# A decoder block with 32 experts: the per-layer projection moved into the weight stream, another last stage, and gate blocks in three fp32r passes

## Chip, core and metric

The kernel runs on one core of a Trainium2 chip. The metric is device time in microseconds (us) of one launch; three runs of the kernel before took 1187.55 to 1190.87 us, the median is 1190.28. A further execution was recorded by the hardware profiler; the rows below come from it.

## The reference

One block works on 256 tokens of width 1024, all in float32:

- `xn = rmsnorm(h)`, one input projection to q, k, v (8 heads of 64), forget logits, a convolution input and two branch gates.
- Branch A: causal attention with a cumulative forget bias, then a product with `w_attn_out`. Branch C: a gated linear unit, a causal depthwise convolution of width 31, LayerNorm, swish, a product with `w_conv_out`. `h += (sigmoid(g_a) * A + sigmoid(g_c) * C) @ w_o`.
- `h += MoE(rmsnorm(h))`: a router picks 4 of 32 experts for a token; an expert is a clamped gated unit of three 1024x1024 matrices (gate, up, down) with biases.
- `h += sigmoid(rmsnorm(h) @ w_ple_gate) * (p @ w_ple_proj)`, and a last `rmsnorm`.

The weights of the experts are 32 x 12 MB, nearly all of the 438 MB that the kernel reads.

## The kernel before, in words

Each engine has one program written out by hand in its own order; semaphores join them. SP issues nearly all transfers into one DMA queue, in program order, and a wait on SP holds back every transfer behind it.

**Front.** The input projection runs in 18 blocks of 256 columns (`BLOCKS`): ten for the convolution input, q, k and v, and eight gate blocks (`FIRST_GATE` = 10 and on). The weights of block n lie in `ring_low[n % 8]`. Blocks 1 to 9 are computed in three fp32r products (high x high, high x low, low x high): ScalarE copies the block to fp32r (`high_part`, into `w_parts_r`, which lies over `wide`), VectorE subtracts (`low_part`, into `ring_parts`, which lies over `ring_low`), and TensorE's `project` (L659) makes 48 matmuls. Block 0 and the gate blocks are plain float32: 16 matmuls, recorded as 32. Each of the eight attention units has one gate block ahead of its scores on TensorE; VectorE's `softmax` and `TAPS_UNIT` = 11 steps of the convolution (L1227, 124 steps in all) belong to a unit. LayerNorm's statistics and its application stand in units 5 and 6.

**Between.** `branch` A and `branch` C (L760), `project_out` (L780), the router (L798), ranks. VectorE's merges of the branches alternate with steps that split the experts' biases into bf16 parts (L1362 to L1372); the first of them waits for the six bias transfers. SP loads `w_o` into `wide` (L492) once block 9 is done, then the branches' matrices, the six pieces of expert 0 where their places come free, the biases after `silu_ready` (L506). `ple_project` (L806) computes `p @ w_ple_proj` here and in the first pass, where TensorE would otherwise wait; `start_sums` (L857) puts `gatesT @ b_down` into the four accumulator banks at the end of the first pass.

**Stream.** A matrix is two pieces of 2 MB, so an expert has six, and the ring holds six. `load_chunks` asks for a piece of expert i when TensorE has used that piece of expert i-1. For one expert TensorE does the gate product, the up product (`pe_expand`, L332), the sum of the expert before (`pe_combine`, L363), the next expert's gather (L299), transposes (L340) and the down product (`pe_down`, L353). `kept_gate` names gate pieces that are loaded early into places that are free by then, so that the stream skips them: half of the gate matrix of expert 30 and half of that of expert 31. `over_passes` runs the first pass, a loop over pairs of experts, and the last experts written out.

**Last stage.** After the experts each engine reads a flag and branches (`overflow`) over a loop for experts with more than 64 tokens. Then the gate matrix `w_ple_gate` comes in four pieces of 1 MB; ScalarE makes the high parts (L1117), GpSimd and VectorE the low parts (`gate_low`, L136). TensorE turns the tokens (L790) and multiplies in three passes (L927) into five column pieces; sigmoid, product, sum, square and scaling follow piece by piece.

Of the kernel before, what the change touches and what calls it, by code (L numbers as in the profile page):

```python
# [19 lines left out]
ALU = mybir.AluOpType  # L20
# [11 lines left out]
def build_block(nc, x, p, norm_mix, w_in, b_forget, w_attn_out, conv_w, conv_b, conv_ln_g, conv_ln_b,  # L32
# [39 lines left out]
    with ExitStack() as ctx:  # L72
# [59 lines left out]
        def gate_low(eng, ops, c, tiles, done):  # L132

            eng.wait_ge(s["pg_high"], c + 1)
            cols = slice(tiles[0] * D, (tiles[-1] + 1) * D)
            ops.tensor_tensor(gate_part(c, 1)[:, cols], ring_low[:, c, cols], gate_part(c, 0)[:, cols],  # L136
                              ALU.subtract).then_inc(s[done], 1)
# [43 lines left out]
        w_proj_sb = view(wide, 4096, 6144, "p (k n) -> p k n", k=KP)  # L181
# [11 lines left out]
        kept_gate = {E - 2: [(0, 2, reg_d[:, 0:2048]), (2, 1, reg_f[:, 512:1536]), (3, 1, wide[:, 7168:8192])],  # L193
                     E - 1: [(0, 4, reg_e[:, 0:4096])]}
# [42 lines left out]
        def tap(j, m):  # L237
# [6 lines left out]
        ple_bank = [[bank[4], bank[5]], [bank[0], bank[1]]]  # L244
# [15 lines left out]
        names = """pg_high pg_low_p pg_low_v x_high x_low w_high w_low consts params_turned params_ready sumsq mean_sq rstd normed x_turned hnT_ready  # L260
# [3 lines left out]
            branch_a branch_c merge_step merged wo_tiles wo_done h_mid first_rows  # L264
# [11 lines left out]
        N_CONST = 22  # L276
        N_PARAM = 7
# [81 lines left out]
        def pe_combine_tile(pe, i, b, t):  # L359

            pe.wait_ge(s["y_ready"], i + 1)
            for n in range(2):
                last = nc.tensor.matmul(acc_bank[t][n][:, :], selT[n * 64:(n + 1) * 64, b, t * P:(t + 1) * P],  # L363
                                        y_sb[n * 64:(n + 1) * 64, :], start=False, stop=True,
                                        skip_group_check=True)
            return last

        def pe_combine(pe, i, b):
            pe_combine_tile(pe, i, b, 0)
            pe_combine_tile(pe, i, b, 1).then_inc(s["combined"], 1)  # L370
# [60 lines left out]
        def over_passes(eng, first, body, last, pairs=E // 2 - 1):  # L431

            first()
            with eng.Fori(0, pairs) as pair:
                body(pair * 2 + 1, pair * 2 + 1, 1)
                body(pair * 2 + 2, pair * 2 + 2, 0)
            last()

        def overflow(eng, body, end=None):
# [3 lines left out]
            with eng.If(n > SLOTS):  # L443
                with eng.Fori(0, E) as e:
                    for chunk in range(1, CHUNKS):
                        body(e * (CHUNKS - 1) + (E + chunk - 1), e, chunk)
                if end:
                    end()
            with eng.Else():
                pass  # L450
# [5 lines left out]
        def _(sp):  # L456
# [32 lines left out]
            sp.wait_ge(s["block_done"], FIRST_GATE)  # L489
# [4 lines left out]
            for slot, src, got in ((AO_SLOT, w_attn_out, ao_dma), (CO_SLOT, w_conv_out, co_dma)):  # L494
                sp.wait_ge(s["block_done"], FRONT + slot + 2)
                sp.dma_start(ring_low[:, slot:slot + 2, :].rearrange("p s (k n) -> p (s k) n", n=D),
                             src[0].rearrange("(k p) n -> p k n", p=P)).then_inc(got, 16)
# [9 lines left out]
            for c in [1, 2]:  # L507
# [3 lines left out]
                if c == CO_SLOT // 2:  # L511
# [4 lines left out]
            sp.wait_ge(s["wo_tiles"], 1)  # L516
            sp.dma_start(w_proj_sb, w_ple_proj[0].rearrange("(k p) n -> p k n", p=P)).then_inc(proj_dma, 16)
            places_free = {E - 2: [("bias_ready", 1), ("cum_parts", 3), ("wo_done", NT)],
                           E - 1: [("wo_done", NT)]}
            for e, pieces in kept_gate.items():  # L520
                for (first_tile, tiles, place), (done, count) in zip(pieces, places_free[e]):
                    sp.wait_ge(s[done], count)
                    c, r = divmod(first_tile, GROUP)
                    rows = w_gate[0, e, c * ROWS:(c + 1) * ROWS, :].rearrange("(p k) n -> p k n", p=P)
                    sp.dma_start(place.rearrange("p (k n) -> p k n", n=D), rows[:, r:r + tiles, :]
                                 ).then_inc(kept_dma, 16)
            with sp.Fori(1, E - 2) as i:
                load_chunks(sp, i, i)
            for i in kept_gate:
                load_chunks(sp, i, i, kept_chunks[i])  # L530
            overflow(sp, lambda i, e, chunk: load_chunks(sp, i, e),
                     lambda: sp.wait_ge(s["chunk_used"], E * CHUNKS * RING))
# [18 lines left out]
        def _(pool):  # L551
# [47 lines left out]
            for c in range(PLE_CHUNKS):  # L599
                gate_low(pool, nc.gpsimd, c, (0,) if c else (0, 1), "pg_low_p")  # L600
# [5 lines left out]
        def _(pe):  # L606
# [28 lines left out]
            def project(n):  # L635
# [8 lines left out]
                if 0 < n < FIRST_GATE:  # L644
# [93 lines left out]
            for u in range(8):  # L738
# [8 lines left out]
                if u == 5:  # L747
                    conv_to_tokens()
            conv_to_channels()
# [18 lines left out]
            branch(4, 0, attn_sb, ao_dma, "attn_ready", (2, 4, 6, 8), "branch_a")  # L768
            pe.wait_ge(s["block_out"], NB)
# [33 lines left out]
            def ple_project(t, steps):  # L803

                for n, k in steps:
# [767 lines left out]
```

## Time and profile before

| | us |
|---|---|
| profiled execution, device time | 1188.16 |
| its span, first to last instruction | 1186.0 |
| TensorE busy (matmul) | 1086.0 |
| VectorE, ScalarE, GpSimd busy | 289.4, 168.5, 24.3 |
| share of the chain that ended last: DMA, TensorE | 54%, 41% |
| mean granted TensorE clock, share of full speed | 0.995 |
| read from memory | 438.17 MB, 370 GB/s over the span |

The chain of waits goes back from the last instruction, at each step to what released it. A row of it is a stretch in which one kind of work was that step; a matmul row counts weight loads too. In the timelines "[... <- X]" is the engine's idle time ahead of the row and what ended it. Matmuls are pipelined, so neighbouring rows overlap by a little. A granted clock of 1.00 is 2.4 GHz, 0.50 is 1.2 GHz.

### The profile page before, as it was taken

The page shows a single profiled execution, that of the slowest core. Times are in us where ns is not written, and L with a number is a line of the kernel's source. Part 1 is how long each engine was busy: PE and PEld are TensorE (multiplying, and loading weights), DVE is VectorE, ACT ScalarE, POOL GpSimd, SP SyncE. Part 2 cuts the span into 40 slices and gives each one's busy share as a digit, 9 for nine tenths or more (in the row PEclk, how much of TensorE's full clock was granted, in tenths as well). Part 3 has the DMA queues.
Part 4 walks back from the last instruction along what each step waited for, and adds up shares of the span by engine and source line. Part 5 has one row for each costly group of instructions (what it writes and reads, how often), then busy time and mean ns, then how long its engine had stood idle before and what let it go on. Part 6 is the DMA issues. An engine that isn't in the chain of part 4 may idle for free.

```text
span 1186.0 us, 15708 instructions
## 1 busy us (share of the span) xinstructions
PE 1086.0 (92%) x6598; PEld 509.8 (43%) x6598; DVE 289.4 (24%) x584; ACT 168.5 (14%) x337; POOL 24.3 (2%) x39
## 2 busy tenths in 40 slices
PE   8999999999999888888888888888888888889987
PEld 6987785433433333333333333333333333333336
DVE  5986244511111111111111111111111111111136
ACT  5412221200110000000000000000000000000133
POOL 2000000000000000000000000000000000000031
PEclk9999999999999999999999999999999999999998
DMA  9774362799999999999999999999999999999950
GB/s 299 246 273 162 130 248 83 287 396 424 429 428 429 429 428 429 428 429 427 430 427 430 426 431 427 429 428 429 429 429 428 428 429 427 430 427 429 427 246 36
DMA packets 52671, 439.62 MB, mean 371 GB/s; under 512 B 5003, under 2 KB 23971, under 8 KB 27556
## 3 DMA queue, kind: packets, MB, share of 16 engines
q1 hardware_dynamic: 52356, 438.19, 88.9%
q10 hardware_dynamic: 288, 1.05, 0.2%
q8 instruction: 20, 0.33, 0.1%
q14 instruction: 7, 0.06, 0.0%
HBM read 438.17 MB, written 1.05 MB: 370 GB/s over the span
## 4 chain that ended last, share of the span: by engine, by line
DMA 54%; PE 41%; DVE 2%; issue 1%; ACT 1%; SPq 0%; POOL 0%; POOLq 0%; DVEq 0%
DMA ring_low<-in_w_up 54%; PE bank L332 16%; PE bank L659 10%; PE bank L353 4%; PE bank L760 2%; PE bank L780 2%; PE bank L299 1%; PE bank L363 1%; PE bank L927 1%; PE bank L690 1%; DMA reg_c<-in_conv_w 1%; PE bank L340 0%; PE bank L714 0%; ACT wide L421 0%; PE bank L857 0%
## 5 line engine op out<-in xcount | busy, mean ns | idle before, releaser
L332 PE MATMUL bank<-ring_low,wide 128*64 128x512 f32 x2016 | 455.5, 596 | 57.9 <-DMA ring_low<-in_w_up 54.7
L332 PEld LDWEIGHTS bank<-ring_low,wide 128*64 128x64 f32 x2016 | 137.9, 136 | 356.4 <-issue 235.8
L353 PE MATMUL bank<-ring_high,wide 128*64 128x512 f32 x1024 | 226.8, 595 | 21.3 <-ACT wide L421 21.3
L353 PEld LDWEIGHTS bank<-ring_high,wide 128*64 128x64 f32 x1024 | 70.7, 137 | 155.9 <-issue 127.9
L398 DVE TENSOR_SCALAR wide<-bank 128x512 f32<-128x512 f32 x32 | 22.1, 691 | 462.4 <-PE bank L332 462.4
L402 DVE TENSOR_SCALAR wide<-bank 128x512 f32<-128x512 f32 x32 | 22.1, 691 | 226.6 <-PE bank L332 226.6
L659 PE MATMUL bank<-hnT,ring_low 128*128 128x256 f32 x288 | 64.4, 382 | 0.8 <-DVE hnT L1182 0.8
L299 PEld LDWEIGHTS bank<-sel,wide 128*128 128x128 bf16 x1536 | 53.7, 118 | 24.8 <-issue 24.8
L363 PE MATMUL bank<-wide 64*128 64x512 f32 x256 | 63.9, 616 | 0.0
L415 ACT ACTIVATE wide<-bank 128x256 f32<-128x256 bf16 x32 | 12.3, 383 | 357.2 <-PE bank L309 357.2
L659 PEld LDWEIGHTS bank<-hnT,ring_low 128*128 128x128 f32 x288 | 54.0, 190 | 9.0 <-DVE hnT L1182 1.2
L299 PE MATMUL bank<-sel,wide 128*128 128x64 bf16 x1536 | 57.1, 198 | 0.4 <-DVE sel L386 0.4
L426 ACT ACTIVATE wide<-bank,gate_slot 128x512 f32<-128x512 f32 x32 | 22.0, 688 | 230.3 <-PE bank L353 230.3
L411 ACT ACTIVATE wide<-wide 128x512 f32<-128x512 f32 x32 | 20.2, 630 | 234.0 <-DVE wide L398 233.0
L1227 DVE SCALAR_TENSOR_TENSOR reg_d<-reg_d,params 128x256 f32<-128x256 f32 x120 | 48.5, 477 | 0.0
L659 PE MATMUL bank<-x_parts_r,w_parts_r 128*128 128x256 f32 x224 | 40.7, 284 | 0.0
L393 DVE TENSOR_TENSOR wide<-bank,params 128x512 f32<-128x512 f32 x32 | 22.1, 691 | 71.2 <-PE bank L309 70.9
L363 PEld LDWEIGHTS bank<-wide 64*128 64x128 f32 x256 | 21.9, 186 | 40.4 <-issue 39.8
L659 PEld LDWEIGHTS bank<-x_parts_r,w_parts_r 128*128 128x128 f32 x224 | 35.0, 192 | 0.5 <-issue 0.4
L136 POOL TENSOR_TENSOR ring_parts<-ring_low,ring_parts 128x1024 fp32r<-128x1024 f32 (+1 forms) x4 | 13.4, 3386 | 932.0 <-ACT ring_parts L1117 932.0
L659 PE MATMUL bank<-x_parts_r,ring_parts 128*128 128x256 f32 x112 | 31.7, 283 | 0.0
L780 PE MATMUL bank<-wide,reg_e 128*128 128x512 f32 x64 | 28.2, 594 | 0.0
(230 smaller groups left out, 694.0 us busy)
## 6 DMA issues: line engine op xcount, KB each, us to landing
ring_high<-in_w_down SPq DMA_DIRECT2D x64, 2048.0 KB, 21.8
ring_low<-in_w_up SPq DMA_DIRECT2D x64, 2048.0 KB, 25.6
ring_low<-in_w_gate SPq DMA_DIRECT2D x62, 2048.0 KB, 24.4
ring_low<-in_w_in SPq DMA_DIRECT2D x18, 1024.0 KB, 8.9
wide<-in_w_o SPq DMA_DIRECT2D x2, 2048.0 KB, 13.2
ring_low<-in_w_ple_gate SPq DMA_DIRECT2D x4, 1024.0 KB, 17.4
ring_low<-in_w_attn_out SPq DMA_DIRECT2D x1, 2048.0 KB, 7.9
ring_low<-in_w_conv_out SPq DMA_DIRECT2D x1, 2048.0 KB, 9.0
```

The costliest lines, as they stand in the source:

```text
L299: last = nc.tensor.matmul(bank_x[:, k * SLOTS:(k + 1) * SLOTS], x_parts[:, t, part, features(k)], sel[:, b, t, 0, :], start=n == 0, stop=n ...
L332: last = nc.tensor.matmul(dst[n * 64:(n + 1) * 64, :], xT[:, GROUP * c + kk, :], at[:, col + n * HALF:col + (n + 1) * HALF], start=False, ...
L353: last = nc.tensor.matmul(bank_y[n * 64:(n + 1) * 64, :], hT[:, k % 4, (k // 4) * 64:(k // 4 + 1) * 64], ring_slot(slot)[:, kk * D + n * H ...
L363: last = nc.tensor.matmul(acc_bank[t][n][:, :], selT[n * 64:(n + 1) * 64, b, t * P:(t + 1) * P], y_sb[n * 64:(n + 1) * 64, :], start=False ...
L393: nc.vector.tensor_tensor(xT, bank_x[:, :].rearrange("p (k s) -> p k s", k=KD), bcast(g_ffn, SLOTS), ALU.mult).then_inc(s["xT_ready"], 1)
L398: nc.vector.tensor_scalar(g_clip, bank_g[:, :], SWIGLU_LIMIT, None, ALU.min).then_inc(s["gclip_ready"], 1)
L402: nc.vector.tensor_scalar(u_clip, bank_u[:, :], SWIGLU_LIMIT, -SWIGLU_LIMIT, ALU.min, ALU.max).then_inc(s["uclip"], 1)
L426: nc.scalar.activation(y_sb, bank_y[:, :], ACT.Copy, scale=gate_slot[:, b:b + 1]).then_inc(s["y_ready"], 1)
L659: last = nc.tensor.matmul(dst[:, j * BLK:(j + 1) * BLK], a, b, start=k == 0 and q == 0, stop=k == KD - 1 and q == len(products) - 1)
L760: last = nc.tensor.matmul(bank[first_bank + m // 2][:, (m % 2) * T:(m % 2 + 1) * T], out_mat(mat)[:, k, m * P:(m + 1) * P], rows[:, k, :], ...
L780: last = nc.tensor.matmul(bank[4 + 2 * t + n][:, :], sig_a[:, k, t * P:(t + 1) * P], w_o_sb[:, k, n * HALF:(n + 1) * HALF], start=k == 0, ...
L1227: ins = nc.vector.scalar_tensor_tensor(out=conv[:, m, :], in0=z_pad[:, m, j:j + T], scalar=tap(j, m), in1=conv[:, m, :], op0=ALU.mult, op1 ...
```

## The change

- All gate blocks run in three fp32r passes. ScalarE's high parts of blocks 10 to 13 come in the first loop, those of 14 to 17 behind the read-out in units 0 to 3. VectorE subtracts block 10 ahead of the units and one block in each unit, between the row maximum and the scaling.
- Eight convolution steps in each unit instead of eleven, 66 ahead of them instead of 72. LayerNorm moves behind the last unit, the transposes back to channels behind branch A.
- `w_o` is loaded after the last gate block, ahead of expert 0's pieces.
- The projection of `p` moves into experts 15 to 19, the down biases into 17 to 20, the load of `w_ple_proj` behind expert 15's pieces; short dummy matmuls take their place in the router's stretch. Experts 13 to 20 are written out between two loops.
- Three gate pieces are kept instead of two, for experts 13, 14 and 16.
- The flag is read and the branch taken ahead of expert 31; last pass and tail are inside both arms. VectorE makes all four low parts of the gate matrix; in the arm that runs here ScalarE's first high part stands ahead of the last copy of y.

```
-        def gate_low(eng, ops, c, tiles, done):
...
+        def gate_low(dve, c):
+
+            dve.wait_ge(s["pg_high"], c + 1)
+            nc.vector.tensor_tensor(gate_part(c, 1), ring_low[:, c, :], gate_part(c, 0),
+                                    ALU.subtract).then_inc(s["pg_low"], 1)
...
-        w_proj_sb = view(wide, 4096, 6144, "p (k n) -> p k n", k=KP)
+        w_proj_sb = view(reg_d, 0, 2048, "p (k n) -> p k n", k=KP)
...
+        MID, MID_END, PLE_AT = 13, 20, 16
+        kept_gate = {MID: [(0, 2, hnT[:].rearrange("p k t -> p (k t)")), (2, 2, reg_b[:, 0:2048])],
+                     MID + 1: [(0, 2, reg_d[:, 0:2048]), (2, 1, reg_f[:, 512:1536]), (3, 1, wide[:, 7168:8192])],
+                     MID + 3: [(0, 4, reg_e[:, 0:4096])]}
...
+        def finish_passes(eng, body, last, tail, between=None, straight=None):
 
             eng.wait_ge(s["flag_ready"], 1)
             n = eng.value_load(flag[0:1, 0:1], min_val=0, max_val=T)
             with eng.If(n > SLOTS):
+                last()
...
             with eng.Else():
-                pass
+                if straight:
+                    straight()
+                else:
+                    last()
+                    tail()
...
-            sp.wait_ge(s["block_done"], FIRST_GATE)
+            for slot, src, got in ((AO_SLOT, w_attn_out, ao_dma), (CO_SLOT, w_conv_out, co_dma)):
+                sp.wait_ge(s["block_done"], FRONT + slot + 2)
...
+            sp.wait_ge(s["block_done"], NB)
             for half in range(2):
                 rows = slice(half * 4, half * 4 + 4)
                 sp.dma_start(w_o_sb[:, rows, :], w_o[0].rearrange("(k p) n -> p k n", p=P)[:, rows, :]
                              ).then_inc(wo_dma, 16)
...
-            for c in range(PLE_CHUNKS):
-                gate_low(pool, nc.gpsimd, c, (0,) if c else (0, 1), "pg_low_p")
...
-                if 0 < n < FIRST_GATE:
+                if n:
                     pe.wait_ge(s["x_low"], 2)
                     pe.wait_ge(s["w_low"], n)
...
             branch(4, 0, attn_sb, ao_dma, "attn_ready", (2, 4, 6, 8), "branch_a")
+            conv_to_channels()
             pe.wait_ge(s["block_out"], NB)
...
+            def middle(e):
+                b = e % 2
+                pe_expand(pe, e, b, 0, kept_gate.get(e, ()), e)
+                if e == PLE_AT - 1:
+                    turn_ple()
+                elif PLE_AT <= e < PLE_AT + 4:
+                    ple_project(*divmod(e - PLE_AT, 2))
+                pe_expand(pe, e, b, 1, before=e)
+                pe_combine(pe, e - 1, 1 - b)
+                if PLE_AT < e <= PLE_AT + 4:
+                    down_bias(*divmod(e - PLE_AT - 1, 2))
+                if e == PLE_AT - 1:
+                    pe.wait_ge(s["pT_ready"], 1)
+                elif PLE_AT <= e < PLE_AT + 4:
+                    pe.wait_ge(s["ple_ready"], e - PLE_AT + 1)
+                gather(e + 1, e + 1, 1 - b)
+                pe_turn(pe, e)
+                pe_down(pe, e, e + 2)
...
+            def straight():
+                act_sigmoid(act, E - 1)
+                act_hT(act, E - 1)
+                gate_high(0)
+                act_y(act, E - 1, 1)
+                after_gate()
...
-            TAPS_FIRST, TAPS_UNIT = 72, 11
+            TAPS_FIRST, TAPS_UNIT = 66, 8
             convolve(38, TAPS_FIRST - 38)
+            low_part(dve, FIRST_GATE)
...
             for u in range(8):
-                softmax(u)
+                softmax_max(u)
+                if FIRST_GATE + 1 + u < NB:
+                    low_part(dve, FIRST_GATE + 1 + u)
+                softmax_scale(u)
                 convolve(TAPS_FIRST + TAPS_UNIT * u, TAPS_UNIT)
...
+            def tail():
+                gate_low(dve, 0)
+                add_experts(0, "tile_combined", 1)
+                take_turned(0, g_ple, 9)
+                take_turned(1, g_ple, 10)
+                rows_low(0)
+                gate_low(dve, 1)
+                rows_low(1)
+                add_experts(1, "combined", E)
+                gate_low(dve, 2)
+                gate_low(dve, 3)
+                take_turned(2, g_ple, 11)
+                take_turned(3, g_ple, 12)
+                rows_low(2)
+                rows_low(3)
```

## Rows read from the trace of the kernel before

**Rows 1.** The chain that ended last, in order of time: start us, us, what.
```profile
40.01 34.74 PE bank L659 x288
...
76.14 6.96 PE bank L659 x32
...
152.01 27.82 PE bank L760 x128
179.84 13.73 PE bank L780 x32
...
348.08 23.20 DMA ring_low<-in_w_up
...
1050.44 25.64 DMA ring_low<-in_w_up
1076.12 3.65 PE bank L332 x16
...
1125.53 6.89 PE bank L332 x32
...
1135.73 7.02 PE bank L353 x32
```
**Rows 2.** Windows: stretch, length, busy by engine, granted clock, DMA share, GB/s.
```profile
90.00:100.00 10.00, 10.00 (x53) 8.13 (x52) 7.53 (x22) 2.28 (x7) 0.00 (x0) 1.00 0.56 211
160.00:165.00 5.00, 5.00 (x25) 4.38 (x24) 0.00 (x0) 0.00 (x0) 0.00 (x0) 1.00 0.93 246
230.00:250.00 20.00, 19.31 (x134) 7.98 (x132) 3.88 (x8) 4.68 (x12) 0.00 (x0) 1.00 0.98 399
250.00:255.00 5.00, 5.00 (x18) 1.74 (x16) 0.00 (x0) 0.69 (x1) 0.00 (x0) 1.00 0.95 354
...
300.00:600.00 300.00, 275.36 (x1708) 103.16 (x1708) 39.33 (x83) 25.63 (x62) 0.00 (x0) 1.00 1.01 428
...
1158.00:1161.00 3.00, 3.00 (x8) 2.33 (x8) 3.00 (x2) 0.00 (x0) 1.47 (x1) 0.50 0.00 0
```
**Rows 3.** Timeline of VectorE, attention to merges: start us, us, operation.
```profile
73.75 3.25 DVE L1227 SCALAR_TENSOR_TENSOR reg_d<-reg_d,params 128x256 f32<-128x256 f32 x8
...
85.16 0.69 DVE L1291 TENSOR_REDUCE sm_stat<-bank 128x2 f32<-128x512 f32 x1 [1.59 <-PE bank L693]
...
87.88 4.43 DVE L1227 SCALAR_TENSOR_TENSOR reg_d<-reg_d,params 128x256 f32<-128x256 f32 x11
...
151.03 1.90 DVE L1334 TENSOR_SCALAR reg_d<-bank,params 128x256 f32<-128x256 f32 x4 [4.78 <-PE bank L731]
...
168.46 1.22 DVE L1362 CAST reg_a<-reg_d 96x2048 bf16<-96x2048 f32 x1
...
182.51 1.22 DVE L1372 CAST reg_a<-reg_d 32x2048 bf16<-32x2048 f32 x1
```
**Rows 4.** Groups by line and shape: count, busy us, mean ns, idle before.
```profile
L120 DVE TENSOR_TENSOR ring_parts<-ring_low,w_parts_r 128x2048 fp32r<-128x2048 f32 x9 | 20.5, 2288 | 2.0 <-ACT w_parts_r L979 2.0
...
L979 ACT ACTIVATE w_parts_r<-ring_low 128x2048 fp32r<-128x2048 f32 x9 | 17.2, 1907 | 2.2 <-DMA ring_low<-in_w_in 2.2
```
**Rows 5.** Timeline of TensorE, the tail.
```profile
1148.15 1.23 PE L790 MATMUL bank<-ident,h 128*128 128x128 f32 x8 [2.63 <-issue]
...
1151.28 3.02 PE L927 MATMUL bank<-ring_parts,x_parts_r 128*128 128x512 f32 x12
1157.39 4.56 PE L927 MATMUL bank<-ring_parts,x_parts_r 128*128 128x512 f32 x12 [3.10 <-DVE ring_parts L136]
...
1162.66 16.92 PE L927 MATMUL bank<-ring_parts,x_parts_r 128*128 128x512 f32 x96
```
**Rows 6.** Timeline of SP's queue: the first transfer issued after the last gate block.
```profile
149.63 0.33 SPq L485 DMA_DIRECT2D ring_low<-in_w_up  x1
```
**Rows 7.** Timeline of TensorE, the first pass: projection pieces and bias products.
```profile
231.02 2.74 PE L806 MATMUL bank<-wide,reg_c 128*128 128x512 f32 x6
...
251.11 3.69 PE L857 MATMUL bank<-reg_a 32*128 32x512 f32 x8
```

More of the change, by code:

```diff
@@ L429, in attention_at, with over_passes @@
             return attn_sb[:, u // 2, (u % 2) * P:(u % 2 + 1) * P]
-        def over_passes(eng, first, body, last, pairs=E // 2 - 1):
+        def over_passes(eng, first, body, middle, late=None, done=1):
             first()
[L434 to L439, printed above, removed]
+            with eng.Fori(0, (MID - done) // 2) as pair:
+                body(pair * 2 + done, pair * 2 + done, 1)
+                body(pair * 2 + (done + 1), pair * 2 + (done + 1), 0)
+            for e in range(MID, MID_END + 1):
+                middle(e)
+            late = late or body
+            with eng.Fori(0, (E - 2 - MID_END) // 2) as pair:
+                late(pair * 2 + (MID_END + 1), pair * 2 + (MID_END + 1), 1)
+                late(pair * 2 + (MID_END + 2), pair * 2 + (MID_END + 2), 0)
+        def finish_passes(eng, body, last, tail, between=None, straight=None):
             eng.wait_ge(s["flag_ready"], 1)
@@ L446, in overflow @@
                         body(e * (CHUNKS - 1) + (E + chunk - 1), e, chunk)
-                if end:
-                    end()
+                if between:
+                    between()
+                tail()
             with eng.Else():
-                pass
+                if straight:
+                    straight()
+                else:
+                    last()
+                    tail()
         block = ctx.enter_context(nc.Block())
@@ L514, in _ @@
                 load_first(c)
[L516 to L526, printed above, removed]
@@ L527, in _ @@
[L527 to L532 removed]
+            places_free = [(MID + 1, 1, "cum_parts", 3), (MID + 1, 0, "bias_ready", 1), (MID + 3, 0, "wo_done", WO_DONE),
+                           (MID + 1, 2, "wo_done", WO_DONE), (MID, 0, "logits_done", NT), (MID, 1, "parts_ready", NT)]
@@ new lines, in _ @@
+            for e, n, done, count in places_free:
+                first_tile, tiles, place = kept_gate[e][n]
+                sp.wait_ge(s[done], count)
+                c, r = divmod(first_tile, GROUP)
+                rows = w_gate[0, e, c * ROWS:(c + 1) * ROWS, :].rearrange("(p k) n -> p k n", p=P)
+                sp.dma_start(place.rearrange("p (k n) -> p k n", n=D), rows[:, r:r + tiles, :]
+                             ).then_inc(kept_dma, 16)
+            with sp.Fori(1, MID) as i:
+                load_chunks(sp, i, i)
@@ new lines, in _ @@
+            for i in range(MID, PLE_AT + 1):
+                load_chunks(sp, i, i, kept_chunks.get(i, 0))
+                if i == MID + 2:
+                    sp.dma_start(w_proj_sb, w_ple_proj[0].rearrange("(k p) n -> p k n", p=P)).then_inc(proj_dma, 16)
+            with sp.Fori(PLE_AT + 1, E) as i:
+                load_chunks(sp, i, i)
+            finish_passes(sp, lambda i, e, chunk: load_chunks(sp, i, e), lambda: None, lambda: None,
+                          lambda: sp.wait_ge(s["chunk_used"], E * CHUNKS * RING))
@@ L877, in first_pass, with one @@
                 pe_down(pe, 0, 2)
-                start_sums()
-            def one(i, e, b, kept=(), before=0):
-                pe_expand(pe, i, b, 0, kept, before)
+                pe.wait_ge(s["gatesT_ready"], 1)
+                pe.wait_ge(s["flag_ready"], 1)
+                pe_expand(pe, 1, 1, 0)
+                pe_expand(pe, 1, 1, 1)
+                pe_combine(pe, 0, 0, True)
+                gather(2, 2, 0)
+                pe_turn(pe, 1)
+                pe_down(pe, 1, 3)
+                one(2, 2, 0)
+            def one(i, e, b, before=0):
+                pe_expand(pe, i, b, 0, before=before)
                 pe_expand(pe, i, b, 1)
@@ L1007, in _ @@
                 read_out(n)
-                if n and n + 4 < FIRST_GATE:
+                if n:
                     high_part(n + 4)
```

293 lines of the change are left out of this document (137 added, 156 removed).

## The prediction, made before the changed kernel ran

> **What bounds the kernel now.** I read the chain of waits first, in order of time. Up to 348 us it lies on TensorE without a break: projections, eight attention units with a gate block each, two branch products, output projection, routing, first experts [rows 1]. From there to 1076 us it is a weight matrix arriving, once for each of 25 experts: 25.64 us of transfer and 3.65 us of TensorE, 29.3 us for six pieces of 2 MB, so 4.89 us a piece [rows 1]. The last 110 us are TensorE again and a tail in which engines wait for each other. Second, the windows: where the queue should be full from the first refill on, it moves 399 GB/s between 230 and 250 us and 354 GB/s in the next 5 us, against 428 GB/s later [rows 2]. Third, the engine timelines around the edits [rows 3 to 7]. So a microsecond counts if it brings the start of the weight stream forward, takes bytes out of the stream, or shortens what follows its last piece.
>
> **Gate blocks in three fp32r passes.** Blocks 1 to 9 run that way: 34.74 us for six, 5.79 us each; a gate block in plain float takes 6.96 us [rows 1]. Eight blocks save 9.4 us on the engine that sets the end there. The cost is a copy on ScalarE (1.91 us) and a subtraction on VectorE (2.29 us) for each block [rows 4]; one unit has one block. VectorE's unit now runs from 85.16 to 92.3 us, 7.15 us: the maximum 0.69, eleven convolution steps 4.43 (0.40 each), and 2.0 of scaling and waiting for the exponentials [rows 3]. Three steps go (1.2 us) and 2.29 us come, an estimated half of it in that wait: again about 7.2 us. TensorE's unit is about 9.2 us and falls to about 8. VectorE's cover is thus thin (under 1 us), but what TensorE needs of it, the scaled probabilities and the next block's low part, is done before the convolution steps of the unit. Behind a block's wait for its low part the next unit's scores are queued, and VectorE's maximum waits for those, so a late subtraction would come round. The unhidden part is the first: six steps less and one subtraction more end at 76.9 us, where the convolution steps ended [rows 3], and block 10 wanted to start at 76.14 [rows 1]: 0.8 us. If the cover failed, 2.29 us a unit come back; if it holds better, nothing is gained beyond 9.4. I take 9.4 - 0.8. Eight transposes also leave the stage for its end (1.0 us, by eight in the tail, 1.23 with their latency [rows 5]). The last gate block ends at 149.6 - 9.6 = 140.0 us.
>
> **What follows it on TensorE.** Branch A starts 2.4 us later as before and takes half of 27.82 us [rows 1]: to 156.3. The transposes back to channels now stand behind it, so the second branch waits for scaling (1.90 [rows 3]), the end of the sigmoids (0.4, an estimate: a quarter of four that trail the scaling) and a product over 1024 columns (1.2, half of a subtraction over 2048 [rows 4]), less half of the transposes beside it: 3.4 us of stall; 4.7 if ScalarE's table load falls into it, 0 if the old order's cover were still there. VectorE has nothing else queued that could be late for it. Branch C ends at 174.6, the first half of the output projection (13.73) could end at 188.3, against 193.57 now [rows 1].
>
> **But SP's queue is reordered.** The low parts keep `wide` in use, so w_o is loaded after the last gate block, ahead of four pieces of expert 0, and the six bias transfers queue behind all of it; before, only two pieces of 2 MB were left when the last gate block ended, at 149.63 [rows 6]. From 140.0: a microsecond to start, 4.2 MB of w_o at 377 GB/s (211 at a share of 0.56 [rows 2], an estimate from that load of the same row length), 11.1; four pieces, 19.6; 0.8 MB of biases at 246 GB/s [rows 2], 3.3; landed at about 175.5. VectorE waits for them ahead of the first merge, and the chain of bias parts and merges from 168.46 to 182.51 [rows 3] is 14.05 us: the last merge at 189.6, and a quarter of 13.73 us behind it: 193.0. If the biases don't wait behind the large transfers the other end, 188.3, holds. I take the queue, since everything stands on it in order. TensorE then idles some 4 us ahead of the projection.
>
> A gap of 3.10 us in the tail brought the granted clock to 0.50, the 1.2 GHz level, and twelve matmuls that had taken 3.02 us took 4.56 [rows 2, 5]; a gap of 2.63 us did not [rows 5]. So the first quarter may take 1.5 us more, of which 0.7 survives the waits for the later merges: 193.7. The Trainium skill, "TensorE: Matmul & The Clock Gate", section "HAM oscillation — how this bites in real kernels", says that a burst behind a long wait starts on the lower clock, which speaks against both new stalls. The trace agrees in the tail. By that rule branch C would start slowly too; the waiting merges hide it in the forecast, but rival (a) below would keep 1.5 us less of its gain.
>
> So of 9.6 us gained in attention nothing is left at the output projection (-0.1).
>
> **Start of the stream.** Four transposes (0.5) and the first projection product (0.4 net of the wait that it hid) leave the path to expert 0: the first refill goes out 0.8 us earlier. In the first pass 2.74 us of projection and 3.69 us of bias products leave TensorE [rows 7], so pieces are freed earlier and the queue no longer starves: 20 x 29/428 + 5 x 74/428 = 2.2 us [rows 2]. Together 3.0 (bounds 0.8 and 8).
>
> **In the stream.** Three gate pieces are loaded in the front instead of two, one piece less: -4.89. The projection's 1 MB matrix moves into it: +2.45. Moved work (four transposes, eight products, four bias products, some 12 us: 3.69, and 16 projection pieces at 0.46 [rows 7]) lands on experts 15 to 20. TensorE is idle 24.6 of 300 us in the stream [rows 2], 2.4 us an expert. With three skipped pieces in four experts it falls up to 10 us behind the queue; a piece is asked for 25.6 us ahead of landing, of which 4.9 is its own, so the queue tolerates more than that. The matrix is issued behind expert 15's pieces without a wait of its own; each product's wait for ScalarE's copy stands behind an up product (6.89 [rows 1]). Hidden; without that cover 12 us.
>
> **The end.** The arrival at 1076.1 was expert 29's second up piece [rows 1]. For expert 31's: 1076.1 + 58.7 - 3 x 4.89 + 2.45 - 3.0 = 1119.5. Behind it 3.65, then 3.3 (1132.42 to 1135.73) and 7.02 [rows 1]: the last down product ends at 1133.5 instead of 1142.75. Before, the kept pieces were used so late that TensorE, not the queue, set this: that gives 3.8 of the 9.2 us.
>
> The tail: today 43.25 us from there. TensorE's idle 2.63 us (issue) around the branch [rows 5] moves ahead of expert 31, where it has slack. VectorE now does all four subtractions alone, 9.2 us [rows 4], the first while the last down product runs. Now the gate matrix lands 2.45 us apart from 12.3 us after that up arrival on: its first copy ends 0.2 us after the last down product and holds the y copy, queued behind it on ScalarE, by that; TensorE's combination and VectorE's sum wait for it. Counted from the end of that product: token half 0 summed at 3.9, product start at 6.5 behind two transposes, takes, copy and row part; first two column pieces in four steps of 2.8 (16.92 us [rows 5] over six such shares) with the second transposes (0.9) between, to 18.6; the rest, four shares, 11.3, to 29.9; then 6.4 as now, from 1179.6 to 1186.0. 36.3 us, 7.0 less. If VectorE's order is late the bound is today's 43.25.
>
> **Sum.** 1133.5 + 36.3 = 1169.8 of span, 16.2 less than 1186.0. The profiled execution took 1188.16, so 1172.0; the median of the runs shown, 1190.28, is 2.1 above that execution and their lowest 0.6 below it. I say 1172.
>
> **Rivals.** (a) The biases overtake, or w_o loads faster, and the front keeps its gain: 193.7 - 188.3, 5 us more: 1167. For: small transfers over few partitions; against: one queue. (b) The new tail is as long as the old, because the gate matrix now lands behind the last piece of the stream and one engine subtracts: +7.0: 1179. Against: the first subtraction is done as the tail's first sum starts, and the branch is out of the way. (c) The middle doesn't hide its work: TensorE falls behind, the queue runs dry, 12 us come back: 1184. Against: the slack of 2.4 us an expert. (d) The attention units: the copy sits ahead of the exponentials and the subtraction ahead of the scaling. If only the subtractions came onto TensorE's path, 8 x 2.29 = 18 us: 1190, no change. If four copies in those units (7.6) came too, 26 us, and the bias queue moves with the last gate block one for one: 1198, slower. It decides from about 2.7 us a unit on. For: VectorE's thin cover; against: TensorE needs the scaled rows 2 us after they are done.
>
> **Chances.** Forecast 0.55 (own range 1168 to 1176), (a) 0.13, (b) 0.14, (c) 0.08, (d) as no change 0.05, as slower 0.05. Within 0.3% (3.6 us, what a measurement of this kernel can tell from no change) lie 0.05; faster 0.90. The range 1164 to 1184 leaves out (d) and the edges.
>
> **What would show it.** Gate blocks of 5.8 us on TensorE with no wait for the low part after the first; VectorE's first bias copy waiting for a DMA until about 175 us, and TensorE idle ahead of the output projection; 428 GB/s from the second refill on; no wait of TensorE for weights around experts 13 to 20 and waits again from about 22; the last down product near 1133 us and 36 us from there to the end. Wrong it is if the gate blocks wait for VectorE, the queue idles in the middle, or the first gate product starts later than 8 us after the last down product.

## The result and the profile after

The changed kernel took 1188.25 us (median of 20 runs, 1185.41 to 1191.12), the kernel before 1190.28: a ratio of 0.9978, with an interval of 0.9968 to 0.9988. So it is 2 us (0.2%) faster, where 18 had been predicted. The profiled execution took 1188.6 us, its span 1186.8.

Where the gain went is read from a few points in time. "Both mends" is the changed kernel with two orders put right, experiment e3 below; its column shows which of the predicted points were within reach.

| point on the path, us | before | predicted | changed | both mends |
|---|---|---|---|---|
| last gate block ends | 149.6 | 140.0 | 143.9 | 141.7 |
| biases landed | 167.7 | 175.5 | 183.05 | 170.4 |
| first half of the output projection ends | 193.6 | 193.7 | 201.3 | 192.9 |
| first refill of the ring | 227.46 | 226.7 | 234.56 | 226.12 |
| expert 30's second up piece landed | 1100.7 | 1090.1 | 1100.5 | 1092.5 |
| expert 31's second up piece landed | 1125.3 | 1119.5 | 1130.8 | 1121.9 |
| last down product ends | 1142.75 | 1133.5 | 1151.0 | 1135.9 |
| end of the span | 1186.0 | 1169.8 | 1186.8 | 1172.5 |

A landing is the issue of a transfer plus its time to landing (expert 31's second up piece before: 1106.1 and 19.2). The stream starts 7.1 us later than before, and its last up piece lands 5.5 us later. The last down product ends 20.2 us behind that piece, where it was 17.5 before. So it ends 8.3 us later in all, and the tail behind it is 7.5 us shorter. The chain of waits of the changed kernel (start us, us, what) names both places:

```profile
78.85 7.47 PE bank L671 x48
...
137.91 5.94 PE bank L671 x48
...
166.62 16.43 DMA reg_d<-in_b_up
183.08 1.24 DVE reg_a L1415
...
185.90 22.30 PE bank L791 x48
...
230.71 7.09 PE bank L333 x32
...
1109.25 7.09 PE bank L354 x32
1116.33 2.90 issue
1119.64 1.72 PE bank L333 x7
1121.36 3.56 issue
1124.91 15.81 PE bank L333 x57
...
1144.02 7.02 PE bank L354 x32
```

In [rows 1] this chain stayed on TensorE through branch C and the output projection. Now it leaves TensorE at 166.62 for a bias transfer (`in_b_up`), on which VectorE's cast waits, and behind the cast the merges. Near the end, expert 31's gate product stands still twice with the word "issue": the engine waited for nothing that the profile shows. The timeline of TensorE shows the same places with the idle time ahead of each group in brackets:

```profile
14.82 8.81 PE L671 MATMUL bank<-hnT,ring_low 128*128 128x256 f32 x32 [0.79 <-DVE hnT L1229]
...
164.51 15.74 PE L770 MATMUL bank<-reg_a,ring_low 128*128 128x256 f32 x64 [3.36 <-DVE reg_a L1391]
185.90 22.30 PE L791 MATMUL bank<-wide,reg_e 128*128 128x512 f32 x48 [5.65 <-DVE reg_e L1405]
...
1119.23 0.41 PE L319 MATMUL bank<-reg_a,hot 96*64 96x512 bf16 x2 [2.90 <-issue]
1119.47 1.88 PE L333 MATMUL bank<-ring_low,wide 128*64 128x512 f32 x7
1124.91 8.71 PE L333 MATMUL bank<-ring_low,wide 128*64 128x512 f32 x25 [3.56 <-issue]
```

and the windows (stretch, length, busy by engine, granted clock, DMA share, GB/s) show what the DMA queue moved around the biases, and the clock behind the stalls:

```profile
150.00:155.00 5.00, 5.00 (x25) 4.41 (x24) 0.00 (x0) 0.00 (x0) 0.00 (x0) 1.00 1.00 395
170.00:175.00 5.00, 5.00 (x25) 4.41 (x24) 0.00 (x0) 0.00 (x0) 0.00 (x0) 1.00 1.00 426
175.00:180.00 5.00, 5.00 (x25) 4.29 (x23) 0.00 (x0) 0.00 (x0) 0.00 (x0) 1.00 1.00 222
...
176.00:177.00 1.00, 1.00 (x6) 0.90 (x5) 0.00 (x0) 0.00 (x0) 0.00 (x0) 1.00 1.00 168
...
182.00:183.00 1.00, 0.00 (x0) 0.00 (x0) 0.00 (x0) 0.00 (x0) 0.00 (x0) 1.00 1.04 425
...
185.00:190.00 5.00, 4.10 (x6) 1.87 (x7) 4.87 (x6) 0.00 (x0) 0.00 (x0) 0.66 1.01 364
...
1120.00:1125.00 5.00, 1.44 (x9) 0.27 (x7) 0.00 (x0) 0.00 (x0) 0.00 (x0) 0.91 1.03 431
1125.00:1130.00 5.00, 5.00 (x13) 1.88 (x14) 0.00 (x0) 0.00 (x0) 0.00 (x0) 0.50 1.01 426
```

From 150 to 180 us the 16 DMA engines are busy throughout. The bulk of the large pieces is through at about 176 us (the last part of the last one lands at 179.9); then the same share moves 168 to 219 GB/s until 180 us, which are mostly the bias transfers. From 180 to 183 us the queue moves 330 to 425 GB/s again, what stands behind the biases, and one bias transfer is still missing. The time from issue to landing of the three `b_gate` and the three `b_up` transfers shows it:

```profile
DMA to landing us min/median/max: 13.3/13.8/14.1
DMA to landing us min/median/max: 13.6/13.9/16.4
```

Issued from 164.40 to 166.62, five have landed by 180.3 and the sixth lands at 183.0. Behind the stalls in expert 31 the granted clock is 0.50, the 1.2 GHz level, for 5 us.

### The profile page after: what moved, and what is told of

It reads as the page before. It is cut to its first block, busy times and chain, and to the rows that moved or that the text cites. A ratio compares the mean times of both kernels' runs of the same rounds, so it can differ in the third digit from the quotient of the medians.

```text
span 1186.8 us, 15880 instructions
## 1 busy us (share of the span) xinstructions
PE 1087.2 (92%) x6742; PEld 516.4 (44%) x6742; DVE 307.1 (26%) x593; ACT 182.3 (15%) x345; POOL 10.9 (1%) x35
## 4 chain that ended last, share of the span: by engine, by line
PE 47%; DMA 45%; DVE 4%; issue 2%; ACT 1%; SPq 0%; POOL 0%; POOLq 0%; DVEq 0%
DMA ring_low<-in_w_up 43%; PE bank L333 20%; PE bank L354 7%; PE bank L671 7%; PE bank L791 2%; PE bank L364 2%; PE bank L300 2%; DMA reg_d<-in_b_up 1%; PE bank L770 1%; DVE reg_d L1274 1%; PE bank L952 1%; PE bank L828 1%; PE bank L702 1%; PE bank L341 1%; DVE ring_parts L120 1%
## 5 line engine op out<-in xcount | busy, mean ns | idle before, releaser
L333 PEld LDWEIGHTS bank<-ring_low,wide 128*64 128x64 f32 x2000 | 140.6, 137 | 340.9 <-issue 243.6
L671 PE MATMUL bank<-x_parts_r,w_parts_r 128*128 128x256 f32 x480 | 89.2, 288 | 0.8 <-DVE ring_parts L120 0.8
L671 PEld LDWEIGHTS bank<-x_parts_r,w_parts_r 128*128 128x128 f32 x480 | 76.0, 195 | 2.5 <-issue 2.4
L671 PE MATMUL bank<-x_parts_r,ring_parts 128*128 128x256 f32 x240 | 68.6, 286 | 0.0
L671 PEld LDWEIGHTS bank<-x_parts_r,ring_parts 128*128 128x128 f32 x240 | 46.7, 195 | 0.0
L120 DVE TENSOR_TENSOR ring_parts<-ring_low,w_parts_r 128x2048 fp32r<-128x2048 f32 x17 | 38.8, 2287 | 2.4 <-ACT w_parts_r L1005 2.4
L1005 ACT ACTIVATE w_parts_r<-ring_low 128x2048 fp32r<-128x2048 f32 x17 | 32.3, 1904 | 2.1 <-DMA ring_low<-in_w_in 2.1
```

The lines of the kernel that those rows point to most:

```text
L120: nc.vector.tensor_tensor(ring_parts[:, n % FRONT, :], ring_low[:, n % FRONT, :], w_parts_r[:, n % 4, :], ALU.subtract).then_inc(s["w_low" ...
L333: last = nc.tensor.matmul(dst[n * 64:(n + 1) * 64, :], xT[:, GROUP * c + kk, :], at[:, col + n * HALF:col + (n + 1) * HALF], start=False, ...
L671: last = nc.tensor.matmul(dst[:, j * BLK:(j + 1) * BLK], a, b, start=k == 0 and q == 0, stop=k == KD - 1 and q == len(products) - 1)
L1005: nc.scalar.activation(w_parts_r[:, n % 4, :], ring_low[:, n % FRONT, :], ACT.Copy).then_inc(s["w_high"], 1)
```

## The experiments

Theory after reading the trace: two orders each spend some 7 us of the gain. On the queue of SyncE (SP in the profile) the biases stand behind 12.6 MB, and the merges stand behind the biases on VectorE. And the branch ahead of expert 31 makes TensorE wait for its instructions where nothing hides it. Rivals: the bias transfers are slow by themselves; the stall is something else in expert 31; the attention units or the middle cost what was gained.

**e1: the biases ahead of two pieces.** SyncE's queue before the edit (start us, us, transfer), of the changed kernel:

```profile
143.89 0.92 SPq L508 DMA_DIRECT2D wide<-in_w_o  x2
144.85 1.00 SPq L497 DMA_DIRECT2D ring_high<-in_w_down  x2
145.89 0.46 SPq L497 DMA_DIRECT2D ring_low<-in_w_up  x1
146.39 1.00 SPq L497 DMA_DIRECT2D ring_low<-in_w_gate  x1
164.40 0.33 SPq L518 DMA_DIRECT2D reg_d<-in_b_gate  x1
```

```diff
             for c in (4, 5):
                 load_first(c)
-            sp.wait_ge(s["block_done"], NB)
-            for c in (3, 0):
-                load_first(c)
             sp.wait_ge(s["silu_ready"], 1)
...
+            for c in (3, 0):
+                load_first(c)
```

> One edit to the changed kernel: on SyncE's queue the six bias transfers go out ahead of two of the four 2 MB pieces of expert 0 (w_gate 0 and w_up 0), still behind VectorE's silu product, whose tile they overwrite (164.4 us in the changed kernel). Theory (queue): the biases were late because 4 MB of w_o and 8 MB of pieces stood ahead of them. Then they land at 166 to 171 instead of 183.05, VectorE's first bias copy no longer waits behind the second branch product, TensorE goes from that product (180.2) straight into the output projection at full clock, whose first half ends at about 194 instead of 201.4, and the kernel takes 7 to 8 us less, about 1181. The two pieces that move back are needed only at 230 us. Rival (small rows): the bias transfers themselves are slow (96 partitions, 4 KB rows); then they still take some 16 us from issue, land at about 181 to 183, and the time stays at 1188.

Measured: 1180.61 us, a ratio of 0.9927 to the kernel before (0.9903 to 0.9951). VectorE's cast and TensorE's next products:

```profile
172.70 1.22 DVE L1414 CAST reg_a<-reg_d 96x2048 bf16<-96x2048 f32 x1 [3.74 <-DMA reg_d<-in_b_up]
```
```profile
164.18 16.96 PE L769 MATMUL bank<-reg_a,ring_low 128*128 128x256 f32 x64 [3.36 <-DVE reg_a L1390]
180.98 20.76 PE L790 MATMUL bank<-wide,reg_e 128*128 128x512 f32 x48
```

The cast starts 10.4 us earlier, the output projection follows branch C without a gap, and expert 0's gate product starts at 225.22 instead of 230.71. The queue theory holds, and the median moved by as much as expected, but the trace gives the front only 5.5 us of the 7.0 that the span is shorter. Another 1.4 are the clock in expert 31: behind its two stalls 25 products of the gate matrix took 7.28 us here and 8.71 in the profile of the changed kernel, which the edit does not touch. The rival has a share: five of the biases landed within 3.8 us of their issue, by 169.7, and the last one after 6.4, at 172.7, not by 171.

**e2a and e2b: the branch.** In e2a TensorE alone takes expert 31 ahead of the branch; in e2b the condition is turned round, so that the arm that runs stands directly behind it.

```diff
 e2a
-            finish_passes(pe, further, last_one, tail)
+            last_one()
+            finish_passes(pe, further, lambda: None, tail)
 e2b
-            with eng.If(n > SLOTS):
+            with eng.If(n <= SLOTS):
+                if straight:
+                    straight()
+                else:
+                    last()
+                    tail()
+            with eng.Else():
                 last()
                 with eng.Fori(0, E) as e:
...
-            with eng.Else():
-                if straight:
-                    straight()
-                else:
-                    last()
-                    tail()
```

> One edit to the changed kernel, on TensorE alone: expert 31 stands ahead of the branch instead of in both of its arms; the other engines keep theirs. Theory (the branch costs TensorE's instruction fetch, and ahead of expert 31 nothing hides it): the two idle stretches in expert 31's gate product (2.90 and 3.56 us, released by nothing but issue) leave it, its gate and up products end about 7 us earlier relative to their weights, and the stall turns up between the last combination and the tail's first transposes, where the wait for VectorE's sum hides part of it: 3.5 to 7 us less, 1181 to 1185. Rival (the stall is the distance of expert 31's weights, or a wait that the trace does not show, and not the branch): expert 31's gate product keeps its idle time and the time stays at 1188.

> One edit to the changed kernel: the condition is turned round on every engine, so that the arm that runs stands directly behind the branch and the arm that doesn't (the loop over further rows) behind it. Theory (a far jump): TensorE's stall comes from jumping over an arm whose instructions have not been fetched; falling through costs under 1 us, expert 31's gate product has no idle stretch, and the kernel takes 6 to 7 us less, 1181 to 1182. Rival (any branch): the fetched instructions are dropped at the branch whichever way it goes; the two stretches stay at 2.9 and 3.6 us and the time at 1188.

Measured: e2a 1188.35 us (0.9983, 0.9969 to 0.9997); e2b 1183.23 us (0.9948, 0.9931 to 0.9964). TensorE's timeline of e2a:

```profile
1136.62 7.09 PE L354 MATMUL bank<-ring_high,wide 128*64 128x512 f32 x32
...
1151.17 1.59 PE L801 MATMUL bank<-ident,h 128*128 128x128 f32 x8 [4.68 <-issue]
1152.55 1.06 PE L376 MATMUL bank<-ident_b 128*128 128x512 bf16 x2
1154.63 3.59 PE L376 MATMUL bank<-ident_b 128*128 128x512 bf16 x8 [1.03 <-issue]
```

and of e2b:

```profile
1116.78 3.60 PE L333 MATMUL bank<-ring_low,wide 128*64 128x512 f32 x16
1120.54 3.65 PE L333 MATMUL bank<-ring_low,wide 128*64 128x512 f32 x16 [0.15 <-DMA ring_low<-in_w_gate]
...
1137.23 7.09 PE L354 MATMUL bank<-ring_high,wide 128*64 128x512 f32 x32
...
1147.46 1.34 PE L801 MATMUL bank<-ident,h 128*128 128x128 f32 x8 [0.36 <-DVE h L1550]
1148.64 2.32 PE L376 MATMUL bank<-ident_b 128*128 128x512 bf16 x10
```

In both, expert 31 runs without the stalls, and its last down product ends at 1143.6 and 1144.25 instead of 1151.04: they belong to the branch. In e2a they come back in the tail, as 4.68 and 1.03 us, and the tail takes 44.4 us from there, in e2b 36.9: the expectation that VectorE's sum would hide part of it missed. In e2b, where the running arm follows the branch, no stall of this kind is left in expert 31 or in the tail's first products. It is the jump over the arm, not the branch as such. Each stall of the changed kernel has one packet of 16 KB on the queue that fetches instructions, here in the windows from 1116 to 1118 and from 1121 to 1125:

```profile
q8 instruction: 1, 0.02, 3.4%
q8 instruction: 1, 0.02, 1.7%
```

e2a has two such packets between 1146 and 1154, and the kernel before one between 1145 and 1148, in its stall of 2.63 us. A packet alone is no stall: e2b has one between 1119 and 1121, while TensorE works. e2b gained 5 us and not 6.5, because with expert 31 on time the tail waits for the first piece of the gate matrix, its copy and its subtraction.

**e3: both.** The edits of e1 and e2b.

> The changed kernel with the biases ahead of two pieces and the two arms of the branch in the other order. If both theories hold the two gains add, since one lies ahead of the weight stream and the other behind it: 7.5 + 6.5 = 14 us less, about 1174, within 2 us of the 1172 that had been predicted for the change. If the queue alone is right 1181, if the branch alone 1182, if a start of the stream that comes earlier only makes the end wait for something else, more than the sum of the two single gains gives.

Measured: 1174.54 us (1171.73 to 1177.72), a ratio of 0.9877 (0.9855 to 0.9899). Single gains against the changed kernel: 7.6 and 5.0; together 13.7. Within the scatter of the runs they add. The chain of its end:

```profile
1112.03 22.12 DMA ring_low<-in_w_ple_gate
1134.18 1.92 ACT ring_parts L1151
1136.12 2.29 DVE ring_parts L135
1138.41 0.61 DVE h L1549
```

**e4a and e4b: gate blocks in plain float32 again,** w_o loaded before the attention units; e4a on the changed kernel, e4b on e3.

```diff
-                if n:
+                if 0 < n < FIRST_GATE:
                     pe.wait_ge(s["x_low"], 2)
...
-                if FIRST_GATE + 1 + u < NB:
-                    low_part(dve, FIRST_GATE + 1 + u)
...
+            sp.wait_ge(s["block_done"], FIRST_GATE)
             for half in range(2):
                 rows = slice(half * 4, half * 4 + 4)
```

> The changed kernel with its gate blocks back in plain float32 (no copy and no subtraction for them in the attention units) and w_o loaded before the attention units again; the rest of the change and SyncE's order of pieces and biases stay. Theory (what attention gained was spent in the queue): the last gate block ends about 7.5 us later (151.5 instead of 143.9), the second branch product with it (188), but the biases, with no w_o ahead of them, land ahead of the first merge's need (about 176), so TensorE goes straight on and the first half of the output projection ends at about 201.5 as in the changed kernel: 1187 to 1190, the same time. Rival (the three passes are worth their 7.5 us as they stand): 1195 to 1197.

> The same undoing on top of the kernel with the biases ahead of two pieces and the arms swapped (1174.5). Theory: with nobody waiting for the biases the attention part is worth what it shortens on TensorE: 7 to 8 us more than that kernel, 1181.5 to 1182.5. Rival (the front has another bound behind attention, so the part is worth little there too): 1175 to 1178.

Measured: e4a 1186.19 us (0.9955, 0.9941 to 0.9969), e4b 1182.53 (0.9936, 0.9915 to 0.9958). In e4a the output projection starts at 187.8 without a gap, its first half ends at 201.7 and expert 0's gate product starts at 231.06, against 201.3 and 230.71 with the three passes. The time is even 2 us shorter than the changed kernel's and below the 1187 that had been expected. So in the changed kernel as it stands the three passes, with the late load of w_o that they need, gain nothing; with the queue mended they gain 7 to 8 us (1182.5 against 1174.5; 7.0 by the ratios to the kernel before, which was timed again beside each). What attention gained was spent waiting for the biases.

**e5: TensorE kept busy ahead of branch C.** Fourteen products into a free bank during the wait for the silu product, on top of e3.

```diff
             pe.wait_ge(s["block_out"], NB)
+            for _ in range(14):
+                nc.tensor.matmul(bank[0][:, :], ident_b[:], ident_b[:].unsqueeze(1).broadcast_to([P, 4, P]),
+                                 start=True, stop=True)
             branch(0, 1, silu_out, co_dma, "silu_ready", (1,) * KA, "branch_c")
```

> The kernel with both mends (1174.5) and fourteen idle matmuls on TensorE, into a bank that is free, in the 3.4 us in which it waits for VectorE's silu product ahead of the second branch product. Theory (clock): that product takes 16.8 us instead of the 14.0 of the first branch product of the same shape because the granted clock falls to 0.5 to 0.7 behind the wait; kept busy it takes 14.0, the output projection starts 2.8 us earlier, the last merge (184.5) comes just in time for its last quarter, and the kernel takes about 2.8 us less, 1171.5 to 1172. Rival (the second product is slow for another reason, such as the DMA writes beside it): it stays at 16.8 and the time at 1174.5; or the merges become the bound and 1 us is left of it.

Measured: 1172.92 us (1170.76 to 1173.36), a ratio of 0.9846 (0.9827 to 0.9864), the lowest median here. Branch C of e5:

```profile
163.85 14.05 PE L769 MATMUL bank<-reg_a,ring_low 128*128 128x256 f32 x64 [0.34 <-DVE reg_a L1393]
```

It takes 14.05 us, and from the last gate block to expert 0's gate product the trace has 2.7 us less than e3. The medians give 1.6 and the ratios to the kernel before 3.7, with intervals that overlap, so the size is open. One reason can be seen in e4b's trace: there the same wait of 3.36 us cost nothing.

```profile
169.63 14.05 PE L770 MATMUL bank<-reg_a,ring_low 128*128 128x256 f32 x64 [3.36 <-DVE reg_a L1386]
```

Behind that wait branch C took 15.74 to 17.00 us in seven profiled executions and 14.05 in this one: the lower clock is likely there, not certain.

**e6: the merges ahead of the wait.** VectorE's four pairs of merges stand before its wait for the biases; SyncE's order is as in the changed kernel.

```diff
+            for m in range(4):
+                merge(m)
             dve.wait_ge(bias_dma, 16 * 6)
...
-            merge(0)
...
```

> One edit to the changed kernel, on VectorE alone: its four pairs of merges stand ahead of the wait for the biases and the chain of bias parts instead of between its links; SyncE's order stays. Theory (what costs is the merges queued behind the wait, not the late landing itself): the biases land at 183 as before, the merges follow the second branch product as it goes, TensorE goes straight into the output projection, and the gain is that of the other order on SyncE's queue, 7 to 8.5 us: 1180 to 1181; the bias parts are done at about 191, ahead of the sums that need VectorE at 194 and of expert 0 at 225. Rival (w_o or the DMA load beside it holds the output projection): 1188.

Measured: 1182.67 us (0.9936, 0.9916 to 0.9957). VectorE in e6:

```profile
181.18 0.69 DVE L1403 TENSOR_TENSOR reg_e<-reg_e,bank 128x512 f32<-128x512 f32 x1 [2.04 <-PE bank L770]
181.90 0.69 DVE L1405 TENSOR_TENSOR reg_e<-reg_e 128x512 f32<-128x512 f32 x1
183.50 1.22 DVE L1417 CAST reg_a<-reg_d 96x2048 bf16<-96x2048 f32 x1 [0.91 <-DMA reg_d<-in_b_up]
```

The biases land at 183.5, as late as in the changed kernel, and nobody minds: expert 0's gate product starts at 225.19, in e1 at 225.22, and the spans are 1180.0 and 1179.8. The medians are 2 us apart (1.1 by the ratios) with overlapping intervals, and e6's lies above the 1180 to 1181 that had been expected. What cost time was the merges queued behind the wait.

## Why the prediction was wrong

**Attention: right.** The forecast was 9.6 us. Counted from the start of block 1 to the end of the last gate block, before took 128.2 us (21.4 to 149.6) and e3 119.1 (22.6 to 141.7): 9.1. Blocks take 5.94 us, and the first waits for its subtraction by 0.8 as reckoned. The changed kernel's own profile shows 120.6: its first gate block took 7.47 us, at a granted clock of 0.50 from 79.6 to 82.8 us. In the six other profiles with three passes that block, behind the same wait, took 5.98 or 5.99. VectorE did not bind: rival (d), which gives nearly the measured time, is not what happened. Its mechanism is absent: VectorE waits 0.5 to 3.1 us for TensorE ahead of the maximum in each unit but the first. A time that agrees is no sign of the mechanism.

**What the start gave away.** Block 0 took 7.17 us in the profile before, 8.81 in the one after, and 7.17 to 9.46 in the profiles of the experiments, where its code is the same. That is the granted clock, which differs from execution to execution: from 15 to 20 us it was 1.00 before, 0.68 in the changed kernel and 1.00 in e2a, where the block took 7.17. So of the 3.9 us by which the last gate block ended later than forecast, 1.9 are the start and 1.5 the first gate block, both the clock of this one execution and no step of the prediction. Whether the start is often that fast in the kernel before, one profile can't say.

**Biases: the step that failed first.** The order was seen and its size missed. From the last gate block to the landing, 35.5 us were reckoned (the four terms as written add up to 35.0) and 39.2 measured. The terms for the start, w_o and the pieces held: 31.7, against some 32 to the window in which the rate falls. The term for 0.8 MB of biases did not: 3.3 us by 246 GB/s [rows 2], while they took 7, from the fall of the rate at 176 to 183. Some 1 us of the miss is the rate: five of the six transfers were there after 4.3 us. The row of 246 GB/s was a window in which pieces still moved, and the rate here was 168 to 219. The rest, 2.8 us, is the sixth transfer, which landed alone while the queue already moved what stood behind it. A last transfer that lags by 1.5 to 3.9 us behind the five others' median shows in every profile but e4b's, where all six landed within 2.9 us of their issue; why it lags stays open. With the last gate block 3.9 us later than forecast, the first half of the output projection ended 7.6 us later than forecast. This split is that of one execution: in e2a the last gate block ended at 141.3 and the biases landed at 180.8, and the first refill went out at 234.58 all the same, as the output projection took 23.64 us and the granted clock in the router's stretch, from 219 to 226 us, was 0.57, where it had been 1.00. e1 and e6 show that the place of a few lines, on SyncE's queue or on VectorE, decides over 5.5 us. Rival (a) named the missing 5 us as a chance; it needed an edit that the change did not have.

**Clock behind a wait.** The prediction cited the Trainium skill, "TensorE: Matmul & The Clock Gate", section "HAM oscillation — how this bites in real kernels", for both new stalls: a burst behind a long wait starts on the lower clock. The traces agree, but for one execution: the granted clock was 0.66 from 165 to 170 and from 185 to 190 us, branch C lost 1.7 to 3.0 us in seven of eight executions with the wait, and the output projection's first 48 products took 22.30 us behind 5.65 us of idle time, 20.76 in e1 without it. The prediction let the merges hide branch C's part; with the biases mended, it lies on the path (e5).

**Start of the stream: right.** From the first refill to the landing of expert 5's second up piece there were 143.8 us before and 141.7 after, 2.1 less; 2.2 had been forecast.

**In the stream: right but for some 3 us.** From there to expert 30's piece 724.25 us, where three pieces less and the projection matrix give 721.95. The queue never ran dry: every window of 20 us from 340 to 1100 moved 425 to 431 GB/s. The mean from 540 to 860 was 427.3 against 428.5 before, which is 0.9 us; 0.24 MB more of fetched instructions (0.57 against 0.33 MB on the instruction queue) are 0.6. The rest stays open. Behind it expert 31's second up piece took 30.3 us where an expert takes 29.4, as in e1, while it took 29.4 in the seven other profiles with the change: 0.9 more. Rival (c) did not come.

**The branch: the step that failed second.** "It moves ahead of expert 31, where it has slack": before, the stall was 2.63 us [rows 5], and TensorE's idle time per expert is 2.4 us. But expert 31's pieces arrive at the end of a full queue, so its slack lies in front of the last up piece, and the stall grew to 2.90 + 3.56 us. With the clock at 0.50 behind it, gate and up product ended at 1140.7, where the weights (landed at 1130.8, and 3.65 of product) allowed 1134.5: 6.2 us, the largest single miss, of which up to 1.4 are the clock, by e1's same stalls. The size of a stall at another branch had been carried over as if it were a constant. That the stall is a fetch of instructions is likely, as each has its packet on the instruction queue. That it grows with the distance of the jump fits 2.63 before, where the other arm held the loop alone, and is argued, not shown; e2b shows only that without the jump it is gone.

The Trainium skill, "Advanced Engine Details and Errata", section "Control Flow Timing", gives a compare-and-branch about 108 ns. Behind the branch that falls through (e2b) the trace shows no idle time of TensorE that is not a wait for weights; behind the one that jumps it shows 6.5 us, so the measurement decides what this jump costs. Its section "ISA Cache" says that instructions are held in lines of 16 KB. The trace agrees in the size: 35 packets with 0.57 MB on the instruction queue, 16 KB each.

**The tail: right.** 36.3 us forecast, 35.8 in the changed kernel, 36.6 in e3. That the first copy of the gate matrix ends 0.2 us after the last down product is so in e3 (1136.1 against 1135.9).

The misses add up: the refill 7.9 us late (3.9 from the last gate block, 3.7 from the biases, 0.3 behind them), 2.5 in the stream to expert 30 and 0.9 behind it, 6.2 at the branch, less 0.5 in the tail: 17.0, which is 1186.8 less 1169.8. With both mends the time is 1174.5, 2.5 above the forecast: the gains that were forecast are in the change, and two orders in it spend most of them.

## What to carry to other kernels

When a transfer is moved behind large ones, price the small transfers by a row of their own kind, to the landing of the last one, and list every instruction queued behind the wait for them: moving four merges, or the biases ahead of two pieces, brought expert 0's first product 5.5 us forward. A branch is not free where the engine that sets the end has to jump: put the arm that runs directly behind it, and look for "issue" behind every branch. A part that shortens one stage pays only when the next thing to arrive comes earlier too; undo it alone, on the kernel as it is and on the mended one, to see which.

## What the runs showed of the hardware

- TensorE stood still 2.90 and 3.56 us after a jump over an arm that didn't run, 4.68 and 1.03 at another place, 2.63 in the kernel before, and not at all where the running arm follows the branch. In each of the two longer stalls of the changed kernel one packet of 16 KB moved on the instruction queue.
- Behind 12.6 MB the queue moved six bias transfers of 128 KB at 168 to 219 GB/s, with the 16 engines' share at 1.0. Five landed within 14.1 us of their issue and the sixth after 16.4, beside 330 to 425 GB/s of later transfers; in e1, with two pieces less ahead, it was 3.8 and 6.4 us.
- The same block of 32 products at the start took 7.17 to 9.46 us in different executions, by the granted clock; up to 2.3 us of difference between executions come from there alone.
- Fourteen dummy matmuls in a wait of 3.36 us kept the clock: 14.05 us instead of 16.8 for the next product. One execution of eight had 14.05 without them.
